# Loading all tiles of x first, with the norm weights and the panel weights behind them

### What is the reference?

```python
def rms_norm(x, g):
    x32 = x.astype(jnp.float32)
    y = x32 * lax.rsqrt(jnp.mean(x32 * x32, axis=-1, keepdims=True) + EPS)
    return (y * g.astype(jnp.float32)).astype(x.dtype)
...
h = xn @ w_in            # xn = rms_norm(x, norm1_g[l]), D_MODEL = 1024
...
x = x + merged @ w_o
hn = rms_norm(x, norm2_g)
gt, up = jnp.split(hn @ w_gu, 2, axis=-1)
return x + (jax.nn.silu(gt) * up) @ w_down
```

### What does the change do?

The three small loads of the norm weights of layer 0 move from behind the first tile of x to behind the fourth. The load of weight panel 0 moves from ahead of `x_sample` to behind it. TensorE's transpose of the norm weights and VectorE's copy of them, which stood between the third and the fourth tile of x, move behind the fifth; TensorE no longer stops there for the copy.

With the loop as it stands, the fourth tile's load is followed by the norm weights, then by `x_sample`, then by panels 0, 1 and 2.

```diff
--- before.py
+++ after.py
@@ -1164,11 +1164,9 @@
             for t in range(NTILE):
                 src = A["x_prompt"][0, t * P:(t + 1) * P, :] if t < 4 else A["x_sample"].rearrange("b s d -> (b s) d")
                 e.dma_start(x_rows[0:tile_rows(t), t, :], src).then_inc(x_loaded[t], 16)
-                if t == 0:
+                if t == 3:
                     load_gains(0)
-                if t == 3:
-                    load_panel(0)
-            for p in range(1, RAW_RING):
+            for p in range(RAW_RING):
                 load_panel(p)
             e.dma_start(cst[:, P:KEPT_W], A["consts"][:, P:KEPT_W]).then_inc(consts_loaded, 16)
             e.dma_start(repeat_f[:], A["consts"][:, KEPT_W:CONST_W]).then_inc(consts_loaded, 16)
@@ -1305,9 +1303,6 @@
                 n = tile_rows(t)
                 if t >= 2:
                     e.wait_ge(x_filled, 2 * (t - 1))
-                if t == 3:
-                    turn_gains(0)
-                    e.wait_ge(free(("gains",)), emptied(("gains",)))
                 e.wait_ge(x_loaded[t], 16)
                 for half in range(2):
                     for k in range(4):
@@ -1315,6 +1310,8 @@
                         ins = e.transpose(aux[:, 2 * (t % 2) + half, k * P:k * P + n],
                                           x_rows[0:n, t, kt * P:(kt + 1) * P], ident[0:n, 0:n])
                     ins.then_inc(x_turned, 1)
+            e.wait_ge(x_filled, 2 * (NTILE - 1))
+            turn_gains(0)
             e.wait_ge(x_filled, 2 * NTILE)
 
             def body():
@@ -2240,12 +2237,12 @@
 
             for t in range(NTILE):
                 n = tile_rows(t)
-                if t == 3:
-                    take_gains(0)
                 for half in range(2):
                     e.wait_ge(x_turned, 2 * t + half + 1)
                     e.tensor_copy(x_t[:, 4 * half:4 * half + 4, token_slice(t)],
                                   aux[:, 2 * (t % 2) + half, :].rearrange("p (k n) -> p k n", k=4)[:, :, 0:n]).then_inc(x_filled, 1)
+
+            take_gains(0)
 
             def body():
                 turn = counter()
```

### What did one profiled run look like?

One profiled execution on the slowest core, in us unless ns is written; L12 is line 12 of the kernel. 1 busy time (PEld: TensorE's weight loads), 2 busy tenths in 40 slices (PEclk: granted clock), 3 DMA queues, 4 the chain that ended last, 5 costly groups with the idle time before them and its releaser, 6 DMA issues.

```text
span 1848.2 us, 34677 instructions
## 1 busy us (share of the span) xinstructions
PE 1775.4 (96%) x13454; PEld 1701.5 (92%) x13454; DVE 1057.1 (57%) x2042; ACT 795.0 (43%) x1515; POOL 786.7 (43%) x508
## 2 busy tenths in 40 slices
PE   7998999999999999999999999999999999999998
PEld 6997888899999999999999878878899999999998
DVE  4655786235587637627536658742256874474463
ACT  4443214465466426416433322146554662363352
POOL 2322443432347546546333333425234573474452
PEclk9999999999999999999999999999999999999999
DMA  5232125214323323413122222342053233233122
GB/s 153 69 87 58 52 73 138 74 35 107 89 68 100 108 58 92 128 49 87 50 79 69 71 73 61 81 124 60 24 137 92 70 92 110 63 103 104 50 64 77
DMA packets 285709, 151.52 MB, mean 82 GB/s; under 512 B 17830, under 2 KB 284138, under 8 KB 285546
## 3 DMA queue, kind: packets, MB, share of 16 engines
q1 hardware_dynamic: 285546, 149.30, 29.6%
HBM read 141.89 MB, written 7.37 MB: 81 GB/s over the span
## 4 chain that ended last, share of the span: by engine, by line
PE 77%; DVE 15%; issue 3%; ACT 2%; SPq 1%; DMA 1%; POOL 1%; DVEq 0%; ACTq 0%; POOLq 0%
PE prod L1355 41%; PE prod L1409 8%; PE prod L1411 8%; PE prod L1410 8%; PE aux L1767 2%; DVE scores L2708 2%; DVE top L2706 1%; PE aux L1468 1%; PE aux L1757 1%; DVE in_lo L2255 1%; PE aux L1529 1%; PE aux L1731 1%; DVE in_lo L2495 1%; DVE aux L2478 1%; DVE qiz L2652 1%
## 5 line engine op out<-in xcount | busy, mean ns | idle before, releaser
L1799 POOL TENSOR_TENSOR w_lo<-w_raw,w_hi 128x1024 fp32r<-128x1024 f32 (+1 forms) x158 | 370.8, 2347 | 771.9 <-ACT w_hi L1898 764.4
L1355 PE MATMUL prod<-in_hi,w_hi 128*128 128x288 f32 x1504 | 346.1, 312 | 8.9 <-DVE in_lo L2495 5.0
L1355 PE MATMUL prod<-in_hi,w_lo 128*128 128x288 f32 x1504 | 324.7, 298 | 0.0
L1355 PE MATMUL prod<-in_lo,w_hi 128*128 128x288 f32 x1504 | 324.1, 297 | 0.0
L1898 ACT ACTIVATE w_hi<-w_raw 128x1024 fp32r<-128x1024 f32 (+1 forms) x158 | 163.0, 1032 | 249.6 <-PE prod L1355 249.4
L1355 PEld LDWEIGHTS prod<-in_hi,w_hi 128*128 128x128 f32 x1504 | 241.5, 192 | 25.8 <-issue 18.6
L1355 PEld LDWEIGHTS prod<-in_hi,w_lo 128*128 128x128 f32 x1504 | 244.3, 190 | 0.0
L1355 PEld LDWEIGHTS prod<-in_lo,w_hi 128*128 128x128 f32 x1504 | 244.3, 191 | 0.0
L1409 PE MATMUL prod<-t_hi,ff_hi 128*128 128x288 f32 x704 | 208.8, 297 | 1.5 <-ACT in_sum L1950 0.7
L1355 PE MATMUL prod<-mid_hi,w_hi 128*128 128x288 f32 x960 | 207.6, 298 | 2.0 <-DVE mid_lo L2255 2.0
L1410 PE MATMUL prod<-t_lo,ff_hi 128*128 128x288 f32 x704 | 207.9, 295 | 0.0
(11 more groups left out here) (318 smaller groups left out, 3233.0 us busy)
## 6 DMA issues: line engine op xcount, KB each, us to landing
w_raw<-in_w_in SPq DMA_DIRECT2D x76, 512.0 KB, 3.8
ff_gate<-in_w_ffn_gu SPq DMA_DIRECT2D x44, 512.0 KB, 5.2
ff_up<-in_w_ffn_gu SPq DMA_DIRECT2D x44, 512.0 KB, 4.1
w_raw<-in_w_ffn_down SPq DMA_DIRECT2D x32, 512.0 KB, 4.0
w_raw<-in_w_o SPq DMA_DIRECT2D x16, 512.0 KB, 4.1
w_raw<-in_w_ffn_down SPq DMA_DIRECT2D x16, 384.0 KB, 3.5
k_pages<-in_cache_k SPq DMA_DIRECT2D x32, 128.0 KB, 2.0
v_pages<-in_cache_v SPq DMA_DIRECT2D x32, 128.0 KB, 2.0
```

The costliest lines, as they stand in the source:

```text
L1355: ins = e.matmul(slot(g)[:, h, :], w[:, slot_w, i * P:(i + 1) * P], a[:, i, h * HALF:(h + 1) * HALF], start=first, stop=last)
L1799: e.tensor_tensor(w_lo[:, p % 2, 0:n], w_raw[:, p % RAW_RING, 0:n], w_hi[:, p % 2, 0:n].bitcast(F32), ALU.subtract).then_inc(w_lo_done, 1)
```

### What were the times without the change?

| what | before |
| --- | --- |
| three runs, median (lowest to highest) | 1848.05 us (1847.83 to 1849.48) |
| the profiled execution: its own time / its span | 1849.98 us / 1848.2 us |
| PE busy in the span | 1775.4 us (96%) |
| DVE, ACT, POOL busy | 1057.1, 795.0, 786.7 us |
| chain that ended last, by engine | PE 77%, DVE 15%, issue 3% |
| PE busy in the first fortieth of the span | 7 tenths |
| PE busy from 0 to 5 us, 5 to 10 us, 10 to 15 us, 15 to 21 us | 0.09, 3.72, 4.16, 1.01 us |
| moved by DMA in the same stretches | 135, 361, 238, 210 GB/s |

### What was predicted before the run?

The prediction took TensorE, busy 96% of the span, to bound the kernel, with a prologue waiting on loads. Starting w_hi 2.2 us earlier gave 1848.05 less 2.2, or 1845.9 us, 0.12% less; range 1844.3 to 1848.3 us.

### Faster or slower?

Run time stayed within half a per cent, down by 0.21%.

The changed kernel took 1844.92 us as the median of 14 runs (1842.53 to 1848.61); the kernel before, run beside it, 1849.57 us (1847.35 to 1850.92). The ratio is 0.9979, with a 95% interval of 0.9972 to 0.9986. By the ratio that is 3.9 us less (2.6 to 5.2), where 2.2 us less was forecast; the two medians lie 4.65 us apart. The profiled execution took 1845.36 us, its span is 1843.6 us.

A forecast was written before the change was run, and what follows sets the result against it.

The forecast's parts named there:

- the change acts in the first 17 us: Start of the kernel: the change acts only on the first 17 us, where the chain goes through loads.
- the last tile gates ScalarE: Prologue: ScalarE can finish squares and row factors and start w_hi at 16.68 us only after the last x tile lands.
- the norm weights between the first and the second tile cost about 2 us of waiting: Loads of x: norm weights held the second tile by 2 us; the two tiles' squares start 3.4 us apart.
- the sample tile lands near 11 us: Loads of x: with both loads moved, the sample tile lands near 11 us instead of 14.7.
- Row factors done near 13 us: ScalarE, before w_hi of panel 0: the row factors are done near 13 us.
- Panel 0 lands at 14.2 to 14.7 us, so w_hi starts near 14.5: Panel 0's load, 256 KB more in front: lands at 14.2 to 14.7 us; w_hi starts 2.2 us earlier than 16.68.
- Transposes end near 13.5 us, norm weights near 14.5: TensorE prologue: 1.84 us per large tile from 4.9 us; transposes end near 13.5, last copies and norm weights near 14.5.
- What lies behind w_hi keeps its length: After w_hi of panel 0: the in_lo chain and the rest of the plan keep their lengths.
- The shift reaches the end: Whole kernel: the 2.2 us shift should reach the end, since nothing later waits for a load issued in the prologue.
- "Within 0.2%": Whole kernel's time: a change of at most 0.2%, chance 0.84; faster by more had 0.13, slower 0.03.
- The strongest way to a slower kernel: Prologue: small loads hold panel 0 back by 2 us, w_hi starts at 17.2 us, time 1848.6 us; slower had chance 0.03.

### Why was the prediction right in its direction and its range, and too small in its size?

The main cause of the measured outcome is the landing of the sample tile of x. It was the last thing that ScalarE needed before its row factors, and w_hi, in_hi, in_lo and the first product stand behind these. In the traces it landed at 14.70 us before and at 10.98 us after, and w_hi started at 16.68 and 12.96 us: 3.72 us both times. With only the order of the loads changed and the order on TensorE and VectorE left as it was, the kernel took 0.9979 of before, the same as the whole change.

- The forecast said that the change acts in the first 17 us and that the last tile gates ScalarE: right.
- It said that the norm weights between the first and the second tile cost about 2 us of waiting: right. The second tile's squares came 3.38 us behind the first's before and 1.34 us after. With the norm weights moved alone, w_hi started 2.58 us earlier in the trace; the time was 0.9991 of before, with an interval that reaches 1.0. The forecast that the sample tile lands near 11 us with both loads gone from in front of it was right too (10.98).
- Row factors done near 13 us: right (w_hi, the next on ScalarE, starts at 12.96 us).
- Panel 0 lands at 14.2 to 14.7 us, so w_hi starts near 14.5: wrong, and this is the step that made the forecast 2.2 us. It started from the longest landing of a row that covers five loads of w_raw (10.5 us), where panel 0's own was 9.5 us. Above all it took the 2 us of the norm weights off the tiles of x and not off panel 0, which waited behind them as well. With the norm weights moved alone, panel 0 landed near 11.1 us instead of 13.55; with the whole change, behind the sample tile, at 12.54 us, and ScalarE had no wait for it.
- Transposes end near 13.5 us, norm weights near 14.5: mis-sized. The forecast priced each large tile at the 1.84 us of before. The four took 5.53 us together after the change, 1.38 us each, and the norm weights were copied by 12.93 us. Before, the transposes were broken up by a wait of 1.28 us for the second tile and stops for the norm weights, and TensorE's pace never rose in them.
- What lies behind w_hi keeps its length: right up to the first product, which came 4.23 us behind the start of w_hi both times; wrong by 0.8 us in the products behind it. From the first product to the end of the first panel (the 48 matmuls with panel 0) it was 8.27 us before and 9.10 us after. In both kernels TensorE had stood idle just before, 4.99 us before and 4.72 us after, and in both it started at half pace. Before, the slow stretch lasted 3.0 us, and the panel still ended behind VectorE's in_lo. After, it lasted 5.5 us, at a granted clock of 0.51 from 17.2 to 22.8 us, and TensorE itself was the limit for all 48 matmuls. Hence 3.72 us at w_hi were 2.89 us when the first panel was done. With 28 transposes put into the gap to keep TensorE busy, the clock stayed at 1.00 and 0.83 us came back in the trace. Why the slow stretch was longer after the change stays open: with the order of the loads changed alone it was 3.0 us behind 3.75 us of idling, with the norm weights moved alone 5.8 us behind 5.24 us.
- The shift reaches the end: right. It was 2.90 us at 95 us of the run, and nothing later waited for a load of the prologue. The 4.60 us at the end of this pair of traces hold 1.5 us that came between 95 and 151 us, where the execution before had a mean granted clock of 0.72 near 110 us and the one after 1.00.
- The measured 3.9 us against the 2.89 us that this one trace carries: the interval (2.6 to 5.2 us) holds both. Executions with the same order of loads differ at the start: with the order of the loads changed alone, the first panel was done at 24.50 us, 4.68 us before that of the old kernel and 1.79 us before that of the changed one. Of the 1.79 us, 0.91 us were there at the first product and 0.88 us came in the products behind it, where the slow stretch was shorter. How landings and clock spread over many executions was not measured.
- "Within 0.2%" was given 0.84 of the chance. The measured ratio of 0.9979 lies just beyond that bound, with an interval on both sides of it; the median of 1844.92 us lies in the stated range, towards its low end. That the time came out in the range is in part luck: w_hi came 1.5 us earlier than forecast, and the clock took 0.8 us of that back.
- The strongest way to a slower kernel, the norm weights holding panel 0 back: it did not come. Panel 0 landed before it was needed.

On the order of landing: what stands in front of the gating tile delays it. With panel 0 issued ahead of it, the sample tile landed about 1 us behind panel 0, both before (14.70 against 13.55 us) and with the norm weights moved alone (12.11 against 11.1 us). With panel 0 behind it, it landed first, at 10.98 against 12.54 us. The Trainium skill, page "DMA: Bandwidth & Descriptors", section "Queues, rings and completion order", says that each DMA engine consumes its descriptors in ring order while a transfer is spread over several engines; these landing times are in accord with that and do not prove it.

### What carries over to other kernels?

In a prologue, look for the load whose landing ends the longest wait, and issue ahead of it only what is needed earlier. Small loads can cost far more than their bytes: here 8.5 KB between the first and the second tile went with 2 us more between their squares, and panel 0, issued behind the four tiles, waited for it too. A gain at the start of a kernel that one engine bounds can reach the end whole (2.89 us at the first panel, 2.90 us at 95 us), but an engine that has idled may come back at the lower clock, and how long it stays there can give a part of the gain away (here 0.8 us). A minimum, median and maximum of landings over several loads is not the landing of one of them: take the row of the instruction that reads it.

### What was not expected of the hardware?

The granted clock of the page read 1.00 for the kernel before from 5 to 24 us, and yet its products between 20.9 and 24.0 us went at half the later pace: 13 matmuls started in that window of 3.1 us, and 30 in the 4.0 us behind it. TensorE had been idle for 4.99 us:

```profile
20.91 0.82 PE L1355 MATMUL prod<-in_hi,w_hi 128*128 128x288 f32 x2 [4.99 <-DVE in_lo L2495]
```

The windows view of before:

```profile
20.90:24.00 3.10, 3.09 (x13) 3.10 (x14) 3.10 (x5) 3.10 (x5) 0.00 (x0) 1.00 0.64 169
24.00:28.00 4.00, 3.94 (x30) 3.71 (x29) 4.00 (x4) 0.01 (x1) 2.58 (x1) 1.00 0.03 6
```

So a reading of 1.00 early in a run is to be checked against the time from one matmul to the next.

The 17 short rows of the norm weights, 8.5 KB in three loads, were followed by 1.5 us in which the queues moved 341 KB less than with full tiles behind one another. How much of that is the 1.0 us by which the second tile was issued later (2.71 us instead of 1.67), and how much the short rows on the DMA engines, was not tried.
